# A ring of nine 2 MB places for expert weights in place of six, in a mixture-of-experts block on one Trainium2 core

### What is the reference?

```python
def expert_block(args):
    xb, e = args
    g = jnp.minimum(xb @ w_gate[e] + b_gate[e], SWIGLU_LIMIT)
    u = jnp.clip(xb @ w_up[e] + b_up[e], -SWIGLU_LIMIT, SWIGLU_LIMIT)
    act = g * jax.nn.sigmoid(SWIGLU_ALPHA * g) * (u + 1)
    return act @ w_down[e] + b_down[e]
```

### What does the change do?

- `ring` grows from 24 to 36 rows: nine places (`PARTS`). The parts of all experts are laid round it: part k of expert e is number 6e+k and goes into place (6e+k) mod 9 (`expert_part`). After three experts (18 parts, two rounds) the pattern repeats.
- SP asks for a part when the part nine before it has been used: for k of 0 to 2 that is part k+3 of expert e-2, for k of 3 to 5 it is part k-3 of expert e-1. Its loop takes three experts a turn, and the last two stand behind it.
- The first stage also loads parts 0, 1 and 2 of expert 1, into places 6 to 8. They and expert 0's part 5 are issued after `pv_ps`, ahead of expert 0's parts 3, 0, 1 and 4.
- PE's loop becomes nested: an outer loop of ten turns with three pass bodies, each in an inner loop from its expert's first pass to the next expert's (both loaded from the table, which gets 32 more entries), and two more such loops for experts 30 and 31. The value that PE waits for on a place is worked out from the turn.
- Room: the small tiles of the first stage, half of its `zone`, and the large tiles of the third lie in rows 24 to 35 of the ring; `g`, `u` and `sig` lie in `hT`. The third stage's weights sit 12 rows further round in rows 0 to 23.
- The loads for the third stage wait for expert 30's last `down_ps` (three) and for `xt_ps` of the last pass (one).

```diff
+def expert_part(e, k):
+    n = 6 * e + k
+    return n % PARTS, n // PARTS + 1
+
+def load_ahead(sp, m, t, e, parts):
     for k in parts:
-        sp.dma_start(m.ring[:, 4 * k:4 * k + 4, :], expert_rows(t, 0, k)).then_inc(m.moe_in[k], 16)
+        q, _ = expert_part(e, k)
+        sp.dma_start(m.ring[:, 4 * q:4 * q + 4, :], expert_rows(t, e, k)).then_inc(m.part_in[q], 16)
...
+    low = ring[:, 24:36, :].rearrange("p a n -> p (a n)")
...
+    wq, wqr = early_tile(3, HEADS * NOPE), early_tile(3, HEADS * ROPE)
...
             sp.wait_ge(modb_done, C)
-            load_expert0(sp, m, t, (2,))
+            load_ahead(sp, m, t, 0, (2,))
...
+            sp.wait_ge(pv_ps, HEADS)
+            load_ahead(sp, m, t, 0, (5,))
+            load_ahead(sp, m, t, 1, (0, 1, 2))
             sp.wait_ge(sh_ps, 2)
-            load_expert0(sp, m, t, (3,))
-            sp.wait_ge(pv_ps, HEADS)
-            load_expert0(sp, m, t, (5,))
+            load_ahead(sp, m, t, 0, (3,))
             sp.wait_ge(mix_ps, 4)
-            load_expert0(sp, m, t, (0, 1))
+            load_ahead(sp, m, t, 0, (0, 1))
...
-            with sp.Fori(1, EXPERTS) as e:
...
+            def load(e, v, before, after, parts=range(6)):
+                for k in parts:
+                    q, _ = expert_part(v, k)
+                    if k < 3:
+                        used(k + 3, before)
                     else:
-                        sp.wait_ge(down_ps, last + 1)
-                    sp.dma_start(m.ring[:, 4 * k:4 * k + 4, :], expert_rows(t, e, k)).then_inc(moe_in[k], 16)
+                        used(k - 3, after)
+                    sp.dma_start(m.ring[:, 4 * q:4 * q + 4, :], expert_rows(t, e, k)).then_inc(m.part_in[q], 16)
+
+            load(1, 1, None, last_before(sp, 1), (3, 4, 5))
+            load(2, 2, last_before(sp, 1), last_before(sp, 2))
+            with sp.Fori(1, EXPERTS // 3) as turn:
+                for v in range(3):
+                    load(turn * 3 + v, v, last_before(sp, turn * 3 + (v - 1)), last_before(sp, turn * 3 + v))
+            for e in (EXPERTS - 2, EXPERTS - 1):
+                load(e, e % 3, last_before(sp, e - 1), last_before(sp, e))
...
-            sp.wait_ge(x_ps, n + 1)
+            sp.wait_ge(down_ps, last + 1)
...
+            def arrived(v, turn, k):
+                q, times = expert_part(v, k)
+                pe.wait_ge(m.part_in[q], turn * 32 + 16 * times)
...
-            with pe.Fori(0, n) as i:
-                landed = pe.value_load(m.table[0:1, bass.ds(i, 1)], min_val=0, max_val=EXPERTS - 1) * 16 + 16
+            def one_pass(i, v, turn):
                 pe.wait_ge(xs_sb, i + 1)
-                expand(G, 0, landed)
+                expand(G, 0, v, turn)
...
+            def expert(v, turn, first, end):
+                with pe.Fori(first, end) as i:
+                    one_pass(i, v, turn)
+
+            with pe.Fori(0, EXPERTS // 3) as turn:
+                for v in range(3):
+                    first = first_pass(pe, bass.ds(turn * 3 + (PASSES + 1 + v), 1), v)
+                    expert(v, turn, first, first_pass(pe, bass.ds(turn * 3 + (PASSES + 2 + v), 1)))
+            last = first_of(pe, EXPERTS - 1)
+            expert(0, EXPERTS // 3, first_of(pe, EXPERTS - 2), last)
+            expert(1, EXPERTS // 3, last, n)
```

More of the change, by code:

```diff
@@ L270, in stage_first @@
     m.toeplitz_out, m.brows_in = m.lasting("toeplitz_out"), m.lasting("brows_in")
-    m.moe_in = [m.lasting(f"moe_in{k}") for k in range(6)]
+    m.part_in = [m.lasting(f"part_in{q}") for q in range(PARTS)]
     rows_t, cols_ready, ssum, stds, rstds, normed, x_ps, copied_a, copied_v, silu_ready, silu_zero, mods_ps, mods_sb, moda_ps = (
@@ L1200, in stage_experts @@
     xs = s.sb("xs", [P, 4, P])
-    g = s.sb("g", [P, 512])
-    u = s.sb("u", [P, 512])
-    sig = s.sb("sig", [P, 512])
+    g, u, sig = (m.hT[:, 2 * j:2 * j + 2, :].rearrange("p c n -> p (c n)") for j in range(3))
     actT = s.sb("actT", [P, 4, P])
     y = s.sb("y", [P, 512])
-    moe_in = m.moe_in
     m.even_in = [m.lasting(f"even_in{k}") for k in range(4)]
@@ L1228, in _, with used @@
         def _(sp):
-            with sp.Fori(1, EXPERTS) as e:
[L1231 to L1234, removed]
-                    else:
-                        sp.wait_ge(down_ps, last + 1)
-                    sp.dma_start(m.ring[:, 4 * k:4 * k + 4, :], expert_rows(t, e, k)).then_inc(moe_in[k], 16)
+            def used(k, last):
+                if k < 5:
+                    sp.wait_ge(w_free, last * 5 + (k + 1))
+                else:
+                    sp.wait_ge(down_ps, last + 1)
[4 more added lines that the diff above has]
+                        used(k + 3, before)
+                    else:
+                        used(k - 3, after)
[7 more added lines that the diff above has]
+                load(e, e % 3, last_before(sp, e - 1), last_before(sp, e))
+            last = last_before(sp, EXPERTS - 1)
             n = passes(sp)
@@ L1278, in biases, with weights, expand @@
                 mm.then_inc(bias_ps, 1)
-            def expand(bank, part, landed):
+            def arrived(v, turn, k):
+                q, times = expert_part(v, k)
+                pe.wait_ge(m.part_in[q], turn * 32 + 16 * times)
+            def weights(v, n):
+                q, _ = expert_part(v, n // 4)
+                return m.ring[:, 4 * q + n % 4, :]
+            def expand(bank, part, v, turn):
                 for c in range(C):
                     if c % 4 == 0:
-                        pe.wait_ge(moe_in[2 * part + c // 4], landed)
+                        arrived(v, turn, 2 * part + c // 4)
                     for half in range(2):
                         mm = pe.matmul(ps[SLOTS * half:SLOTS * (half + 1), bank, :], xs[:, c % 4, c // 4 * SLOTS:(c // 4 + 1) * SLOTS],
-                                       m.ring[:, 8 * part + c, half * 512:(half + 1) * 512], start=False, stop=(c == C - 1),
+                                       weights(v, 8 * part + c)[:, half * 512:(half + 1) * 512], start=False, stop=(c == C - 1),
                                        skip_group_check=True)
@@ L1334, in _ @@
                     if f % 4 == 0:
-                        pe.wait_ge(moe_in[4 + f // 4], landed)
+                        arrived(v, turn, 4 + f // 4)
                     for half in range(2):
                         mm = pe.matmul(ps[SLOTS * half:SLOTS * (half + 1), Y, :], actT[:, f % 4, f // 4 * SLOTS:(f // 4 + 1) * SLOTS],
-                                       m.ring[:, 16 + f, half * 512:(half + 1) * 512], start=(f == 0), stop=(f == C - 1),
+                                       weights(v, 16 + f)[:, half * 512:(half + 1) * 512], start=(f == 0), stop=(f == C - 1),
                                        skip_group_check=True)
```

129 lines of the change are left out of this document (74 added, 55 removed).

### What does the profiler show before the change?

How to read it: one execution, slowest core, us unless ns; L and a number is a source line. 1 busy time by engine, 2 the same in 40 slices (tenths; PEclk the granted TensorE clock), 3 DMA queues, 4 the chain that set the end, 5 groups by cost and what they waited for, 6 DMA issues and landing times. The chain is left out here.

```text
span 1947.0 us, 21918 instructions
## 1 busy us (share of the span) xinstructions
PE 1855.7 (95%) x8913; PEld 1054.1 (54%) x8914; DVE 392.5 (20%) x818; ACT 343.6 (18%) x675; POOL 5.3 (0%) x10
## 2 busy tenths in 40 slices
PE   6999799999999999999999997999999999999998
PEld 4757333333333333333333335768888886786664
DVE  1754411011101111111110114542000033110001
ACT  2222311111111111111111113332000032120001
POOL 0000000000000000000000000000000000000000
PEclk9999799999999999999999999999999999999999
DMA  9984399999999999979999999434244413314331
GB/s 393 310 208 156 150 422 428 429 427 430 427 430 428 429 429 427 429 307 429 428 429 427 430 425 312 164 129 172 102 173 172 167 49 130 130 44 173 124 135 65
DMA packets 100582, 558.16 MB, mean 287 GB/s; under 512 B 16600, under 2 KB 33469, under 8 KB 73789
## 3 DMA queue, kind: packets, MB, share of 16 engines
q1 hardware_dynamic: 98084, 553.09, 70.0%
q10 hardware_dynamic: 2458, 4.50, 1.8%
HBM read 552.34 MB, written 5.23 MB: 286 GB/s over the span
## 5 line engine op out<-in xcount | busy, mean ns | idle before, releaser
L1285 PE MATMUL ps<-ring,xs 128*64 128x512 f32 x2112 | 472.4, 594 | 28.4 <-DMA ring<-in_w_up 17.4
L1285 PEld LDWEIGHTS ps<-ring,xs 128*64 128x64 f32 x2112 | 148.5, 137 | 340.6 <-issue 269.2
L1337 PE MATMUL ps<-ring,actT 128*64 128x512 f32 x1056 | 233.9, 595 | 0.0
L1993 PE MATMUL ps<-hT,ring 128*128 128x256 f32 x1024 | 223.9, 379 | 0.2 <-ACT hT L1522 0.2
L1993 PEld LDWEIGHTS ps<-hT,ring 128*128 128x128 f32 x1024 | 194.5, 190 | 29.5 <-issue 2.9
L1337 PEld LDWEIGHTS ps<-ring,actT 128*64 128x64 f32 x1056 | 72.9, 137 | 158.7 <-issue 131.9
L1788 PE MATMUL ps<-hT,ring 128*128 128x256 f32 x512 | 120.2, 391 | 5.8 <-ACT hT L1522 4.7
L1397 DVE TENSOR_SCALAR g<-ps 128x512 f32<-128x512 f32 x33 | 22.8, 691 | 457.5 <-PE ps L1285 457.5
L2003 PE MATMUL ps<-wide,ring 128*128 128x256 f32 x512 | 111.7, 379 | 0.0
L2016 PE MATMUL ps<-ring,wide 128*128 128x512 f32 x256 | 111.0, 592 | 0.0
L1788 PEld LDWEIGHTS ps<-hT,ring 128*128 128x128 f32 x512 | 97.7, 195 | 23.6 <-issue 9.1
(11 more groups left out here) (416 smaller groups left out, 1490.8 us busy)
## 6 DMA issues: line engine op xcount, KB each, us to landing
ring<-in_w_up SPq DMA_DIRECT2D x64, 2048.0 KB, 25.1
ring<-in_w_down SPq DMA_DIRECT2D x64, 2048.0 KB, 22.1
ring<-in_w_gate SPq DMA_DIRECT2D x64, 2048.0 KB, 24.1
ring<-in_mlp_w SPq DMA_DIRECT2D x32, 2048.0 KB, 8.7
ring<-in_w_mod SPq DMA_DIRECT2D x8, 2048.0 KB, 16.3
ring<-in_odd_w_in SPq DMA_DIRECT2D x6, 2048.0 KB, 9.1
ring<-in_w_mod SPq DMA_DIRECT2D x8, 1024.0 KB, 14.5
ring<-in_even_w_in SPq DMA_DIRECT2D x4, 2048.0 KB, 16.7
```

The lines of the kernel that those rows point to most:

```text
L1285: mm = pe.matmul(ps[SLOTS * half:SLOTS * (half + 1), bank, :], xs[:, c % 4, c // 4 * SLOTS:(c // 4 + 1) * SLOTS], m.ring[:, 8 * part + c, ...
L1337: mm = pe.matmul(ps[SLOTS * half:SLOTS * (half + 1), Y, :], actT[:, f % 4, f // 4 * SLOTS:(f // 4 + 1) * SLOTS], m.ring[:, 16 + f, half * ...
L1993: mm = pe.matmul(ps[:, UP[layer][b] + f // 2, (f % 2) * SEQ:(f % 2 + 1) * SEQ], mlp_w1[b][:, c, f * P:(f + 1) * P], hT[:, c, :], start=(c ...
```

### How long did it take before?

| | us |
|---|---|
| median of three runs | 1950.54 (1948.37 to 1951.08) |
| the profiled execution | 1948.93 |
| its span, first to last instruction | 1947.0 |
| first stage | 0 to 236.67 |
| expert stage, first expert product to the last output copy | 236.67 to about 1174.6 |
| third stage | to 1947.0 |

### What was predicted before the run?

It took the expert stage to alternate between PE's pace and the slower weight loads, with 36.0 us of waiting. From 1948.93 us, -14.7 - 8.8 - 0.7 gave 1924.7, stated as a median of 1925.5 us, own range 1921 to 1931, 8-in-10 range 1920 to 1942.

### What happened to the run time?

New time over old: 0.9886, so faster.

| | before | after |
|---|---|---|
| median of the runs, us | 1950.38 (1948.37 to 1951.08, 4 runs) | 1927.78 (1927.24 to 1928.64, 4 runs) |
| profiled execution, us | 1948.93 | 1927.54 |
| its span | 1947.0 | 1925.7 |
| last output copy of the expert stage, in the span | 1174.52 | 1152.83 |
| from there to the end | 772.5 | 772.9 |

The ratio of the times is 0.9886, 95% interval 0.9869 to 0.9903. The profiled executions differ by 21.4 us, and all of it lies in the expert stage: its last copy comes 21.7 us earlier, its first at 264.26 as before (264.27). The third stage is 0.4 us longer. That the first copies agree this closely is chance: in the repeats of the kernel after (again, again2) and in evenlate, which has the same first stage, it comes at 263.97 to 266.55 us. Lengths within the expert stage are therefore the better measure.

What follows compares the result with a forecast made beforehand.

Steps and rivals of the forecast that it cites:

- Part 1: Expert stage before the extra pass: three parts of expert 1 loaded early give lead at the start, gaining 14.7 us.
- Part 2: Expert stage from the extra pass on: nine places let the DMA refill lead there, gaining 8.8 us.
- Part 4: Third stage: its first three loads start earlier, removing a DMA wait on DVE; gain 0.7 us, bounds 0 and 1.4.
- What bounds: Expert stage: passes take 27.33 us by PE's work while DMA lead lasts, then 29.37 us by weight loads; 36.0 us is waiting.
- Part 3: PE's nested loops: the longer turn, 2.95 us at most, hides in 4.1 us available and jumps fetch nothing; cost 0.
- One sign named: Last passes of the expert stage: DMA share below 1, because the DMA waits there for places.
- Rival (c): PE's outer branch: jumps back fetch three or four packets, 5.4 or 7.6 us each; slower, 1961 or 1981 us; chance 0.07.
- (b): PE's outer branch: nine jumps back each fetch two packets, 16.3 us of the gain lost; 1941 us; chance 0.10.
- (a): Expert stage: only one of the two leads is gained, giving 1939.4 or 1933.5 us; chance 0.08.
- (d): Expert stage: bound by bytes, a deeper ring moves none sooner, so no change at 1949 us; chance 0.03.

Runs made afterwards that it cites:

- again: The changed kernel run once more, unchanged, beside the experiments: 1928.90 us, ratio 0.9894 to the kernel before.
- again2: The changed kernel run a second time, unchanged, beside the ten-place kernel: 1927.83 us, ratio 0.9882 to the kernel before.
- evenlate: Changed kernel, but the third stage's first loads wait for the last pass's gather, as in the kernel before: 1928.58 us, ratio 0.9890.
- deep6: Changed kernel with nine places, but parts asked for six ahead and nothing of expert 1 loaded early; slower than the kernel before by 0.1%.
- deep7: Changed kernel, but asking seven parts ahead, one part of expert 1 early; against six ahead, 4.3 us less waiting before the extra pass, 5.3 behind it.
- deep8: Changed kernel, but asking eight parts ahead, two of expert 1 early; against seven ahead, 5.2 us less waiting before the extra pass, 4.2 behind it.
- ten: Changed kernel with a tenth place, a fourth early part of expert 1, five pass bodies and some tiles moved: 1923.34 us, ratio 0.9863 to before.
- five bodies: Changed kernel with six places used, five pass bodies in PE's outer loop, third stage's loads waiting for the last pass: 1964.73 us, one execution.
- held: Changed kernel, but expert 1's three early parts sent only once PE has begun the experts; not within 3 us of the changed kernel.
- Loads4: Changed kernel with four more table loads in PE's sequencer ahead of every pass of the outer loop: 1936.53 us, ratio 0.9934 to the kernel before.
- six bodies: Changed kernel with six pass bodies instead of three in PE's outer loop, five turns: 1938.29 us, ratio 0.9943 to the kernel before.

### Why was the prediction right, point by point?

The forecast was 1925.5 us, the median is 1927.8; -24.2 us was expected against the profiled execution and -21.4 came. By stages some 2.9 us are missing, each figure rounded: 1.5 in Part 1, 0.3 in Part 2 and 1.1 in Part 4.

**What bounds.** Right: passes of 27.33 us while the lead lasts and of 29.37 us behind it, in every kernel here.

**Part 1** is the term that was mis-sized: 14.7 us expected, 13.2 measured (27.1 to 13.9). The reason it gave holds, as the row of depths shows. Against deep6, which runs the same code, the three parts bring 28.3 - 13.9 = 14.4 us. What is lacking points to "Part 3 ... Cost 0": new code has to be fetched once, and the fetches lie in a stream of weights that has no slack. Before, one packet was fetched in the first turn, after, four. The queues from 235 to 320 us, then from 320 to 1100 us:

```profile
q8 instruction: 4, 0.07, 0.3%
...
q1 hardware_dynamic: 22925, 333.92, 100.6%
```

Following the landings of the weights shows what the packets do. A 2 MB load is spread over 16 DMA engines, and PE may go on when the last of its sixteen shares is there. Taking 4.894 us a load away from the landing times, what is left should be constant:

```
                          last of 16 landings, less 4.894 us per load
before, from the packet at 241.6 (2.29 us) on         249.7
after, up to the packet at 267.7                      248.4
after, from load 4 on (packet 267.7, 0.97 us)         250.6
after, from load 14 on (packet 315.3, 1.09 us)        251.2
spread of the sixteen landings of one load: before 1.5 us, after 3.0 us
```

Before, the last landing stays at 249.7, after, at 251.2, 1.5 us later. The reading offered is that in a stream that is never idle an engine that has lost time to a packet does not make it up, and every load ends with the slowest engine. Which engine took which packet the records don't say; that step is inferred from the spread.

The other kernels allow a check. Take the landings against PE's own start (the first output copy), and compare with the kernel before: they lie 1.5 us later in the kernel after, 1.0 and 1.3 in its repeats, 1.2 in deep6, 1.7 in deep7, 1.5 in deep8, 1.8 in ten, 2.3 with five bodies, but 0.4 us earlier in held. With this shift, and 4.894 us for each part of expert 1 loaded early, the waiting before the extra pass comes out within 0.1 us in every one of them (after: 27.1 + 1.5 - 14.7 = 13.9). So a place is worth what the prediction said, and all of the missing 1.5 us lies in where the stream stands. That the packets put it there is argued, not shown. For it: a step comes with the load that lands behind the packet of 267 to 273 us in every kernel that fetches one, and the kernel before has neither. Against a simple rule: that step is 0.3 to 3.5 us for packets of 0.9 to 1.1 us, the packet of 293.3 moves nothing in the kernel after, and held fetches the same four and is not later than before. What sets the size stays open.

**Part 2** right: 8.8 us expected, 8.5 measured; held shows it alone, and the DMA's share in the extra pass went from 0.70 to 1.00. Counted by the landings, the stream of the kernel before slips by 13.5 us there (249.8 to 263.3 in the measure above), that of the kernel after by nothing. One sign named did not come: the DMA's share does not fall below 1 in the last passes (1.01 from 1098.2 to 1125.5 us), since it never had to wait for places.

**Part 3** right that no turn is seen. PE's sequencer after, at a turn of an inner loop (columns as in rows 6):

```profile
L1399 PEldq COMPARE_BRANCH  x1: 67/67/67, 341.9 to 341.9; - x1
L1235 PEldq TENSOR_LOAD <-table x2: 299/302/306, 342.0 to 342.7; - x2
L1326 PEldq FUSED_REGOPS  x1: 47/47/47, 343.6 to 343.6; - x1
```

1.8 us from the branch to the first operation of the next pass, and 2.35 us at an outer turn (314.5 to 316.9), under the 2.95 us allowed for and the 4.1 us available. Loads4 found the edge where the prediction put it: a turn of 4.4 us shows. The jump back fetched nothing, as the prediction took it. The Trainium skill, "Runtime: NRT & Kernel Launch", section on instruction fetch mechanics, has the two rules that the prediction weighed. Its rule that a taken branch out of a window of two lines waits for a fetch is not borne out: jumps back over three, four and five bodies, up to 5.8 packets, fetched nothing. Its other figure, 2048 instructions, would be eight packets. Five bodies stay and six don't, and with six nine packets a turn are fetched, more than the 6.9 that the bodies fill, so these runs agree with that figure without showing the exact size.

**Rival (c)**, and (b) with it, fell for this kernel: behind its nine jumps no pass is longer than its neighbours. It is real in kind: with six bodies it came, at 5.8 to 6.1 us a jump and 4.1 once, where the prediction had 5.4 to 7.6. That the size agrees is in part luck: the prediction had three or four packets at 2.2 us each, while those fetched around a jump take 1.1 us each (four from 396.6 to 413.9 us), PE stands for 3.9 to 4.2 us, and the rest is the clock. At nine jumps of 5.8 us, as many as the kernel after has, the prediction's own sum would have come out slower (it put the point at 4.1 us a jump). Rivals (a) and (d) fell with the two stretches in which the DMA's share rose.

**Part 4** wrong in sign: -0.7 expected, +0.4 measured. The 1.4 us of DMA wait went as said, and 1.10 us of waiting for PE took their place. The rest goes with PE's clock. The first 50 us of the third stage, before and then after; in ten it is the row shown above:

```profile
1174.56:1224.56 50.00, 39.47 (x185) 30.91 (x186) 27.61 (x59) 17.82 (x43) 0.46 (x2) 0.93 0.84 260
```

```profile
1152.87:1202.87 50.00, 39.70 (x183) 31.61 (x184) 27.63 (x59) 17.83 (x43) 0.46 (x2) 0.90 0.73 217
```

PE works for 39.2 to 39.7 of these 50 us, and the granted clock is 0.93, 0.90 and 0.97: stretches at 1.2 GHz in place of 2.4, 6.8, 10.2 and 3.4 us in sum. From the last output copy to the 41st ACT operation behind it (accumulator reads not counted) the kernel before takes 64.42 us, after 64.72 and ten 62.79, and from there on the difference does not grow: it is made in this stretch. Over the kernels:

```
at half clock in the first 50 us   last copy to 41st ACT operation   third stage, us
 3.4                               62.79                             770.96 (ten)
 6.8 in one piece                  63.62                             771.72 (loads4)
 6.8 in two pieces                 64.42                             772.51 to 772.56 (before, deep7, six bodies)
10.2                               64.69 to 64.96                    772.85 to 773.13 (deep6, after, its repeats, evenlate)
10.2                               65.10, 66.09                      773.27 (held), 774.27 (deep8)
```

Deep6 and deep7 differ in no instruction of this stage and lie on two rows, so the moved tiles are not the cause. Each row is one execution a kernel, and the clock also changes between executions of one kernel. Over the whole program the kernel before had a mean granted clock of 0.985 to 0.988 in the 27 executions beside the experiments; the eight at 0.988 took 1948.4 to 1949.4 us, all but one of the others 1950.2 to 1953.5. Its profile is one of those at 0.988, that of the kernel after is at 0.986. Ten took 1921.2 and 1921.8 us at 0.988, and 1924.9 and 1926.0 at 0.985. So a difference of 0.4 us is within what one kernel does by itself, and only the missing -0.7 can be held against the prediction. Why the clock falls oftener in one execution than in another stays open: no run here sets it.

### What carries over to other kernels?

Where a stream of loads and the engine that uses it run at nearly the same pace, buffers are worth their lead and nothing else: one place more is worth one load's time, once for each stretch in which the stream would otherwise stand (here the first stage and the pass without weights), and only until the waiting behind that stretch is used up. Count the two leads apart, and start the loads early or the places bring only one of them. Code laid out several times is free on PE as long as the jump back stays within what the sequencer keeps and the turn within the engine's queued work, but allow for the packets of new code in a full stream: here the landings came 0.8 to 2.3 us later than before in all kernels but one, by amounts that no run explains.

### What did the runs show of the hardware?

- PE's outer loop goes back over five pass bodies (5.8 instruction packets) with no fetch, and over six (6.9 packets) with nine packets a turn and a stop of 3.9 to 4.2 us a jump.
- An instruction packet of 16 KB takes 0.9 to 2.3 us in a full stream. A delay of the landings stays for good where the stream never idles (251.2 to 251.4 us in the measure above from load 14 to load 182); four packets against one went with 1.0 to 1.7 us in six kernels and with none in held.
- A value loaded from a table costs PE's sequencer 0.64 us with its register work (0.30 for the load itself), hidden as long as the whole turn is under some 4.1 us.
- PE's granted clock in the first 50 us of the third stage lies between 0.90 and 0.97 for the same work, and the stage's length differs with it by 2 us between ten and after. It changes from execution to execution of one kernel too.
- Behind three of four such stops PE's granted clock was at half for 3.4 us, and the pass took 5.8 to 6.1 us more in place of 4.1 (six bodies).
